# All eight chunks of the causal depthwise convolution on VectorE, and one more value block ahead of the mean

## The chip, the cores and the metric

The kernel runs on one core of a Trainium2 chip, in float32 throughout. The metric is device time in microseconds (us); three executions of the kernel before took 2156.77, 2160.80 and 2161.74 us, median 2160.8. Engines: TensorE (PE, with its weight loads as PEld), VectorE (DVE), ScalarE (ACT), GpSimd (POOL) and SyncE (SP), which starts the weight transfers.

## The reference, cut to what matters

The program is a chain: a first block (attention, a linear recurrence, 32 routed experts), then a second block of two layers. The change lies in layer 1 of the second block. `h` has 256 tokens and 1024 channels, `mem` 256 tokens and 1024 channels.

```
def conv_module(xn, w_in, b_in, dw_w, dw_b, ln_g, ln_b, w_out):
    h = xn @ w_in + b_in
    a, gate = jnp.split(h, 2, axis=-1)
    h = a * jax.nn.sigmoid(gate)
    h = lax.conv_general_dilated(                       # 31 taps, each channel by itself
        h, dw_w[:, None, :], window_strides=(1,), padding=[(CONV_WIDTH - 1, 0)],
        dimension_numbers=('NWC', 'WIO', 'NWC'), feature_group_count=D_CONV) + dw_b
    h = jax.nn.silu(layernorm(h, ln_g, ln_b))           # mean and variance over 1024 channels
    return h @ w_out

def cross_attn(hn, memn, wq, wk, wv, q_gain, k_gain, wo):
    q = rmsnorm((hn @ wq).reshape(bsz, t_len, C_HEADS, C_HEAD_DIM), q_gain)
    k = rmsnorm((memn @ wk).reshape(bsz, m_len, C_HEADS, C_HEAD_DIM), k_gain)
    v = (memn @ wv).reshape(bsz, m_len, C_HEADS, C_HEAD_DIM)
    ...                                                 # softmax attention, then @ wo

# second_block, for l in (0, 1):
    h = h + (mixer_ab if l == 0 else conv_module)(rmsnorm(h, norm_mix[l]), ...)
    h = h + cross_attn(rmsnorm(h, norm_cross[l]), rmsnorm(mem, norm_mem[l]), ...)
    h = h + swiglu(rmsnorm(h, norm_ffn[l]), ...)
```

Keys and values of the memory don't depend on `h`, so they can be computed anywhere ahead of the cross attention of their layer.

## The kernel before, in words

Each engine runs a program of its own, written out by hand in the order in which it stands; engines meet in named semaphores (`wait_ge(S[...], n)`). Activations lie with channels on the 128 partitions: 8 chunks (`c`) of 128 channels by 256 tokens. Weights come as a stream of 1 MB units through a ring of 12 slots (SP refills a slot when TensorE has counted its unit in `units_done`). A "unit" on TensorE is 16 matmul instructions (32 in the trace's counts, which show each float32 matmul as two) of 128x256, made by `stationary` (L424). Banks are the 8 banks of TensorE's output memory.

The stage around the change, in TensorE's order:

1. `conv_in`: 8 units, each giving a chunk's value and gate halves in bank `j % 4`. ACT takes the sigmoid of the gate (`conv_sig`), DVE multiplies (`gated`, L2094, counted in `hp_ready`) into `hp`, which has 30 columns of padding on the left.
2. The convolution. On DVE a chunk is one scaling (L2107) and 30 multiply-and-add instructions (L2110), each on 128x256 and each dependent on the one before of the same chunk. Chunks are interleaved in groups, (0, 1), (2, 3), (4, 5, 6), so that neighbours in the queue don't depend on each other; every 16th step is followed by a `gated` of a further chunk until all eight are done. Chunk 7 (`ON_PE`) is done on TensorE: ACT writes 31 diagonal matrices (`tap`, 64x64 folded), TensorE multiplies them with shifted views of `hp` (L1103, 62 matmuls), ACT copies one bank (`crossed`), TensorE joins both (L1112) and ACT adds the bias.
3. `ck1`: 4 units for the second memory's keys, each with a sum of squares (`key_sums`, L634). `xg` holds the normalized memory then, which POOL reads back from DRAM (L406).
4. `cv1`: the second memory's values in four blocks `values(1, i, bank)` (L576), two blocks here.
5. The layer norm, which alternates with the rest: L1134 sums all chunks of `hc` over channels (mean), DVE subtracts it (L2128) and ACT squares (`lnsq_ready`), the third value block stands between; L1141 sums the squares, and the fourth value block stands behind it. ACT takes the root (`std`), DVE the reciprocal (L2130) and the scaling (L2132), ACT the sigmoid, DVE the product into `yc` (L2136).
6. `conv_out` (L424 on `B`) needs `yc`, chunk by chunk; then cross attention and the feed-forward part of layer 1, to the end of the program.

Of the kernel before, what the change touches and what calls it, by code (L numbers as in the profile page):

```python
# [32 lines left out]
TAPS = 31  # L33
# [13 lines left out]
AT = {}  # L47
# [99 lines left out]
def build(nc, x, mem, stream, vecs, tables, moe_b, b_down, w_router, b_router, mem_kv, out):  # L147

    with ExitStack() as ctx:
# [10 lines left out]
        xg = sb("xg", [P, C, T])  # L160
# [30 lines left out]
        def V(name, i=0, n=1):  # L191
            return vec[:, VAT[name] + i:VAT[name] + i + n]

        def tb(name):
            return tab[:, TAT[name]:TAT[name] + dict(TABLES)[name]]

        def reg(a, *shape, rows=P):
            n = int(np.prod(shape))
            v = B[0:rows, a:a + n]
            if len(shape) == 2:  # L200
                return v.rearrange("p (a b) -> p a b", a=shape[0])
            if len(shape) == 3:
# [75 lines left out]
        def held(i, a):  # L278
# [14 lines left out]
        ON_PE = (7,)
        NDIAG = 17
        fold = reg(7000, 64)
        diag = reg(7064, NDIAG, 64)
        crossed = csg[:, 0, :]

        GATE_BANKS = (4, 5, 6, 7, 0, 1, 4, 5)

# [16 lines left out]
            dqk_ready dsq_ready dstat_mm dstd_ready drot_mm dqn_ready dv_ready u_ready pooled_ready pool_mix  # L317
            msq_ready mstat_mm mstd_ready memn_ready ck_raw cksq_ready kstd_ready krec_ready kb_mm kn_ready
            cv_ready k_spilled v_spilled kv_back mem_back ksum_mm cq_raw cqsq_ready cqstat_mm cqstd_ready
            f_sig f_h conv_sig hp_ready diag_ready dwc_mm cross_ready hc_pe hc_dve lnsum_mm lnd_ready lnsq_ready  # L320
            lnstd_ready lnz_ready lnsig_ready yc_ready out_stored""".split()
        S = {n: sem(n) for n in names}
        moe_sem_names = """sel_ready selg_ready selT_mm selT_ready xa_mm xgt_ready xs_mm xs_ready y_mm y_ready
# [86 lines left out]
        def _(pe):  # L410
# [6 lines left out]
            def stationary(u, dst, rhs, ready=None, after=None):  # L417

                await_unit(u)
                for m in range(2):  # L420
                    for k in range(C):
                        if ready is not None and m == 0:
                            pe.wait_ge(ready[0], ready[1] + k // ready[2] + 1)
                        mm = pe.matmul(dst[:, m, :], tile(u, m * C + k), rhs[:, k, :], start=(k == 0),  # L424
                                       stop=(k == C - 1))
                        if after is not None and (m, k) in after:
                            after[m, k]()
                mm.then_inc(S["units_done"], 1)
# [661 lines left out]
            for j in range(8):  # L1090
# [3 lines left out]
                    first_unit(5, AT["conv_in"], two(0))  # L1094
                else:
                    stationary(AT["conv_in"] + j, two(j % 4), xn, normed(5) if j == 1 else None)
            c = ON_PE[0]
            pe.wait_ge(S["hp_ready"], c + 1)
            halves = slice(0, 64), slice(64, P)
            for t in range(TAPS):  # L1100
                pe.wait_ge(S["diag_ready"], t + 1)
                for h in range(2):
                    mm = pe.matmul(PS[4 + t % 2][halves[(h + t) % 2], 0:T], diag[halves[h], t % NDIAG, :],  # L1103
                                   hp[halves[h], c, t:t + T], start=(t < 2), stop=(t == TAPS - 2),
                                   skip_group_check=True)
                mm.then_inc(S["dwc_mm"], 1)

            def join_classes():

                pe.wait_ge(S["cross_ready"], 1)  # L1110
                for h in range(2):
                    mm = pe.matmul(PS[4][halves[h], 0:T], tb("ident")[:, halves[1 - h]], crossed,  # L1112
                                   start=False, stop=True, skip_group_check=True)
                mm.then_inc(S["dwc_mm"], 1)

            pe.wait_ge(S["mem_back"], 32)
            for j in range(4):
                if j >= 2:
                    pe.wait_ge(S["ck_raw"], 4 + j - 1)
                stationary(AT["ck1"] + j, two(2 + j % 2), xg)  # L1120
                if j == 0:
                    join_classes()
                if j:
                    key_sums(1, j - 1, 5, 2 * j - 2)
            key_sums(1, 3, 5, 6)

            for i in range(2):
                values(1, i, 6 + i)
            for i, c in enumerate((0, 1, 2, 3) + ON_PE + (4, 5, 6)):
                if c in ON_PE:  # L1130
                    pe.wait_ge(S["hc_pe"], ON_PE.index(c) + 1)
                else:
                    pe.wait_ge(S["hc_dve"], c + 1)
                mm = pe.matmul(PS[0][:, 0:T], tb("ones"), hc[:, c, :], start=(i == 0), stop=(i == C - 1))  # L1134
            mm.then_inc(S["lnsum_mm"], 1)
            pe.wait_ge(S["cv_ready"], 4 + 1)
            values(1, 2, 6)
            for j in range(4):
                pe.wait_ge(S["lnsq_ready"], j + 1)
                for c in (2 * j, 2 * j + 1):  # L1140
                    mm = pe.matmul(PS[1][:, 0:T], tb("ones"), sq[:, c, :], start=(c == 0), stop=(c == C - 1))  # L1141
            mm.then_inc(S["lnsum_mm"], 1)
            pe.wait_ge(S["cv_ready"], 4 + 2)
            values(1, 3, 7)

            def spread_keys_again():
                pe.wait_ge(S["cv_ready"], 8)
# [11 lines left out]
        def _(act):  # L1159
            chain = Chain(act, S["act_chain"])  # L1160

            def f(out_, in_, fn, **kw):
                return act.activation(out_, in_, fn, **kw)  # L1163
# [349 lines left out]
            ffn(0)  # L1513
            norm(5)

            for h in range(2):
                chain.mark(f(fold[64 * h:64 * (h + 1), :], tb("ident")[64 * h:64 * (h + 1), 64 * h:64 * (h + 1)], ACT.Copy))

            def tap(t):
                f(diag[:, t % NDIAG, :], fold, ACT.Copy, scale=V("dw", ON_PE[0] * TAPS + t))\  # L1520
                    .then_inc(S["diag_ready"], 1)

            for j in range(8):
                if j == 2:
                    chain.settle()
                for t in range(3 * j - 6, min(3 * j - 3, NDIAG)):
                    if j >= 2:
                        tap(t)
                if j == 0:
                    await_first(5)  # L1530
                else:
                    act.wait_ge(S["units_done"], AT["conv_in"] + j + 1)
                if j >= 2:
                    act.wait_ge(S["hp_ready"], j - 1)
                f(csg[:, j % 2, :], two(j % 4)[:, 1, :] if j else un[:, 1, :], ACT.Sigmoid, bias=V("cin_b", 8 + j))\
                    .then_inc(S["conv_sig"], 1)
            for t in range(NDIAG, TAPS):
                act.wait_ge(S["dwc_mm"], t - NDIAG + 1)
                tap(t)
            act.wait_ge(S["dwc_mm"], TAPS - 1)  # L1540
            act.wait_ge(S["hp_ready"], C)
            f(crossed, PS[5][:, 0:T], ACT.Copy).then_inc(S["cross_ready"], 1)
            key_chunk(1, 0, 2)
            act.wait_ge(S["dwc_mm"], TAPS + 1)
            f(hc[:, ON_PE[0], :], PS[4][:, 0:T], ACT.Identity, bias=V("dw_b", ON_PE[0])).then_inc(S["hc_pe"], 1)
            for j in range(1, 4):
                key_chunk(1, j, 2 + j % 2)
            for i in range(2):
                copy_values(1, i, 6 + i)
            for j in range(4):  # L1550
                act.wait_ge(S["lnd_ready"], j + 1)
                f(sq[:, 2 * j:2 * j + 2, :], hc[:, 2 * j:2 * j + 2, :], ACT.Square).then_inc(S["lnsq_ready"], 1)
# [4 lines left out]
            for c in range(C):  # L1557
                act.wait_ge(S["lnz_ready"], c + 1)
                f(sq[:, c, :], hc[:, c, :], ACT.Sigmoid, bias=V("ln_b", c)).then_inc(S["lnsig_ready"], 1)
            for i in range(2, 4):  # L1560
                copy_values(1, i, 6 + i % 2)
            norm(6)
            cross(1)
            norm(7)
# [4 lines left out]
        def _(dve):  # L1569
# [528 lines left out]
            gated(1)  # L2098
            steps, gates = 0, 2
            last = {}  # L2100
            for group in ((0, 1), (2, 3), (4, 5, 6)):
                for t in range(TAPS):
                    for c in group:
                        w = V("dw", c * TAPS + t)
                        if t == 0:
                            dve.wait_ge(S["hp_ready"], c + 1)
                            mark(ts(hc[:, c, :], hp[:, c, 0:T], w, V("dw_b", c), ALU.mult, ALU.add))  # L2107
                        else:
                            dve.wait_ge(S["dve_chain"], last[c])
                            o = stt(hc[:, c, :], hp[:, c, t:t + T], w, hc[:, c, :], ALU.mult, ALU.add)  # L2110
                            if t < TAPS - 1:
                                mark(o)
                            else:
                                o.then_inc(S["hc_dve"], 1)
                        last[c] = chain.n
                        steps += 1
                        if steps % 16 == 0 and gates < C:
                            gated(gates)
                            gates += 1
            assert gates == C  # L2120

            dve.wait_ge(S["lnsum_mm"], 1)
            dve.wait_ge(S["hc_dve"], 7)
            dve.wait_ge(S["hc_pe"], 1)
            link(ts(rinv[:, 0:T], PS[0][:, 0:T], 1.0 / D, None, ALU.mult))
            for j in range(4):
                pair = hc[:, 2 * j:2 * j + 2, :]
# [203 lines left out]
```

## Time and profile before

| | |
|---|---|
| median of 3 executions | 2160.8 us (2156.77 to 2161.74) |
| the profiled execution's own time | 2162.02 us |
| its span, first to last instruction | 2160.2 us |
| mean granted TensorE clock (1.0 is 2.4 GHz) | 0.991 |
| busy: PE, PEld, DVE, ACT | 2077.1, 1310.0, 569.1, 398.1 us |
| HBM | 260 GB/s over the span |

The profiled execution took 1.2 us more than the median of the three runs. A difference in the middle of the program is a difference in the end only where nothing later absorbs it; the busy shares alone don't tell that. The stage of the change lies between 1680 and 1850 us from the span's start.

### The profile page before, as it was taken

The numbers are of one execution on the slowest core, as the hardware profiler recorded it, in microseconds if no ns is written. First come the engines' busy times: TensorE is split into PE (matmuls) and PEld (weight loads), VectorE is DVE, ScalarE is ACT, GpSimd is POOL, SyncE is SP. The second block draws the span as 40 slices with busy tenths as digits, with TensorE's granted clock in tenths as the row PEclk, the third lists the DMA queues.
The fourth block names the chain that finished last, engine by engine and source line by source line (L and its number), as shares of the span: only waits on it lengthen the run. The fifth ranks groups of instructions, "written<-read, shape, count | busy, mean of one in ns | idle before, by whom it ended". The sixth has DMA issues, their size and how long they took to land. (4 is left out here: it accounts for less than half of the span.)

```text
span 2160.2 us, 26271 instructions
## 1 busy us (share of the span) xinstructions
PE 2077.1 (96%) x9730; PEld 1310.0 (61%) x9731; DVE 569.1 (26%) x1247; ACT 398.1 (18%) x769; POOL 6.1 (0%) x23
## 2 busy tenths in 40 slices
PE   8999999999999999999999899999999999999999
PEld 7678333333343343333333677878888886888888
DVE  4633111111111111111111366221000794220001
ACT  3431121211212111222111122220000222210000
POOL 0000000000000000000000000000000000000000
PEclk9998899999999999999999899999999999999999
DMA  8254799999989988999999733524444433324420
GB/s 319 80 189 169 291 422 422 421 422 422 406 343 412 422 368 347 422 422 422 422 422 422 284 112 115 195 79 155 147 148 154 169 123 117 117 99 155 156 78 20
DMA packets 78301, 562.24 MB, mean 260 GB/s; under 512 B 8832, under 2 KB 9216, under 8 KB 10144
## 3 DMA queue, kind: packets, MB, share of 16 engines
q1 hardware_dynamic: 77328, 554.94, 64.7%
q0 software_dynamic: 912, 6.42, 0.7%
q8 instruction: 46, 0.75, 0.1%
q14 instruction: 15, 0.12, 0.0%
HBM read 557.14 MB, written 4.19 MB: 260 GB/s over the span
## 5 line engine op out<-in xcount | busy, mean ns | idle before, releaser
L424 PE MATMUL bank<-xn,ring 128*128 128x256 f32 x2144 | 469.5, 380 | 5.6 <-DVE xn L1614 5.0
L771 PE MATMUL bank<-ring,B 128*64 128x512 f32 x1920 | 431.9, 599 | 22.4 <-DMA ring<-in_stream 20.3
L424 PEld LDWEIGHTS bank<-xn,ring 128*128 128x128 f32 x2144 | 407.4, 190 | 64.8 <-issue 9.7
L1163 ACT ACTIVATE B<-bank 128x512 f32<-128x512 f32 (+3 forms) x294 | 152.7, 530 | 1211.9 <-PE bank L424 424.2
L771 PEld LDWEIGHTS bank<-ring,B 128*64 128x64 f32 x1920 | 131.1, 137 | 301.1 <-issue 229.9
L790 PE MATMUL bank<-ring,B 128*64 128x512 f32 x960 | 212.6, 596 | 0.0
L1080 PE MATMUL bank<-B,ring 128*128 128x256 f32 x704 | 155.2, 379 | 0.0
L1080 PEld LDWEIGHTS bank<-B,ring 128*128 128x128 f32 x704 | 134.1, 190 | 17.9
L790 PEld LDWEIGHTS bank<-ring,B 128*64 128x64 f32 x960 | 66.3, 137 | 124.9 <-issue 124.9
L1897 DVE TENSOR_TENSOR B<-bank,mbias 128x512 f32<-128x512 f32 x34 | 23.5, 691 | 406.2 <-PE bank L756 406.2
L424 PE MATMUL bank<-xg,ring 128*128 128x256 f32 x416 | 99.1, 394 | 9.7 <-DMA ring<-in_stream 9.7
L424 PEld LDWEIGHTS bank<-xg,ring 128*128 128x128 f32 x416 | 80.5, 198 | 21.4 <-issue 10.7
L1881 DVE TENSOR_SCALAR B<-B 128x128 f32<-128x128 f32 x66 | 15.9, 283 | 266.6 <-PE bank L712 266.6
L424 PE MATMUL bank<-B,ring 128*128 128x256 f32 x384 | 83.7, 380 | 1.4 <-ACT B L1163 1.4
L2110 DVE SCALAR_TENSOR_TENSOR B<-B,vec 128x256 f32<-128x256 f32 x210 | 83.8, 474 | 0.0
L2073 DVE TENSOR_TENSOR B<-bank,B 128x512 f32<-128x512 f32 x20 | 13.8, 692 | 259.8 <-ACT B L1163 259.8
L1163 ACT ACT_TABLE_LOAD x58 | 74.4, 1283 | 32.7 <-issue 31.6
L424 PEld LDWEIGHTS bank<-B,ring 128*128 128x128 f32 x384 | 72.9, 190 | 12.2 <-ACT B L1163 2.2
L742 PE MATMUL bank<-B 64*128 64x256 f32 x528 | 74.1, 401 | 0.7 <-DVEq L1924 0.7
L724 PE MATMUL bank<-B 128*64 128x512 f32 x280 | 69.6, 619 | 4.1 <-DVE B L1870 4.1
L742 PEld LDWEIGHTS bank<-B 64*128 64x128 f32 x528 | 45.9, 186 | 34.8 <-issue 31.0
L820 PE MATMUL bank<-ring,B 128*128 128x512 f32 x128 | 55.8, 594 | 1.7 <-ACT B L1163 1.7
(309 smaller groups left out, 1488.8 us busy)
## 6 DMA issues: line engine op xcount, KB each, us to landing
ring<-in_stream SPq DMA_DIRECT2D x524, 1024.0 KB, 15.8
mem_kv<-ring POOLq DMA_DIRECT2D x2, 1024.0 KB, 7.1
B<-mem_kv POOLq DMA_DIRECT2D x2, 1024.0 KB, 6.4
xT<-in_x SPq DMA_DIRECT2D x1, 1024.0 KB, 5.0
ring<-in_mem SPq DMA_DIRECT2D x1, 1024.0 KB, 17.9
mem_kv<-xg POOLq DMA_DIRECT2D x1, 1024.0 KB, 4.2
xg<-mem_kv POOLq DMA_DIRECT2D x1, 1024.0 KB, 5.1
out_y<-xT SPq DMA_DIRECT2D x4, 256.0 KB, 2.3
```

The costliest lines, as they stand in the source:

```text
L424: mm = pe.matmul(dst[:, m, :], tile(u, m * C + k), rhs[:, k, :], start=(k == 0), stop=(k == C - 1))
L724: mm = pe.matmul(PS[4][NARROW * h:NARROW * (h + 1), :], sel[:, tk, NARROW * h:NARROW * (h + 1)], xtok[:, tk, at:at + 512], start=(tk == 0) ...
L742: pe.matmul(PS[c // 2][:, (c % 2) * T:(c % 2 + 1) * T], yS[rows, (c % 4) * P:(c % 4 + 1) * P], selgT[rows, :], start=False, stop=False, sk ...
L771: mm = pe.matmul(PS[4 + kind][NARROW * h:NARROW * (h + 1), :], xs[:, k % 4, NARROW * (k // 4):NARROW * (k // 4 + 1)], ring[:, expert_slot( ...
L790: mm = pe.matmul(PS[6][NARROW * h:NARROW * (h + 1), :], hT[0][:, f % 4, NARROW * (f // 4):NARROW * (f // 4 + 1)], ring[:, expert_slot(j), ...
L820: mm = pe.matmul(PS[4 + kind][:, :], xw[:, k, :], ring[:, expert_slot(j), D * kk + 512 * w:D * kk + 512 * (w + 1)], start=(k == 0), stop=( ...
L1080: mm = pe.matmul(PS[m // 2][:, (m % 2) * T:(m % 2 + 1) * T], tile(u, kk * C + m), fh[g % 2][:, kk, :], start=(g == 0 and kk == 0 and m % 2 ...
L1163: return act.activation(out_, in_, fn, **kw)
L1881: last = ts(selg[:, tk, :], sel[:, tk, :], G[:, tk, bass.ds(e, 1)], None, ALU.mult)
L1897: step.link(tt(cast(ge), cast(PS[6][:, :]), spread(bias[0]), ALU.add))
L2073: link(tt(fs[g % 2][:, :, :], gb, fs[g % 2][:, :, :], ALU.mult))
L2110: o = stt(hc[:, c, :], hp[:, c, t:t + T], w, hc[:, c, :], ALU.mult, ALU.add)
```

## The change

Chunk 7 goes to DVE. The groups of the convolution become (0, 1), (2, 3), (4, 5), (6, 7). ACT's taps, its copy `crossed` and its bias pass, and TensorE's L1103 and L1112 go. The keys' banks change from 2 and 3 to 0 and 1, which needs a wait for `gated` of chunks 4 and 5 (`hp_ready` 5 and 6). The third value block moves ahead of the mean's sum, and the fourth from behind the sum of squares to between the two sums; nothing stands behind the sum of squares any more. ACT's copy of the third block moves likewise.

```diff
@@ TensorE
-            c = ON_PE[0]
-            pe.wait_ge(S["hp_ready"], c + 1)
-            halves = slice(0, 64), slice(64, P)
-            for t in range(TAPS):
-                pe.wait_ge(S["diag_ready"], t + 1)
-                for h in range(2):
-                    mm = pe.matmul(PS[4 + t % 2][halves[(h + t) % 2], 0:T], diag[halves[h], t % NDIAG, :],
-                                   hp[halves[h], c, t:t + T], start=(t < 2), stop=(t == TAPS - 2),
-                                   skip_group_check=True)
-                mm.then_inc(S["dwc_mm"], 1)
...
             pe.wait_ge(S["mem_back"], 32)
             for j in range(4):
                 if j >= 2:
                     pe.wait_ge(S["ck_raw"], 4 + j - 1)
-                stationary(AT["ck1"] + j, two(2 + j % 2), xg)
-                if j == 0:
-                    join_classes()
+                else:
+                    pe.wait_ge(S["hp_ready"], 5 + j)
+                stationary(AT["ck1"] + j, two(j % 2), xg)
                 if j:
                     key_sums(1, j - 1, 5, 2 * j - 2)
             key_sums(1, 3, 5, 6)
 
-            for i in range(2):
-                values(1, i, 6 + i)
-            for i, c in enumerate((0, 1, 2, 3) + ON_PE + (4, 5, 6)):
...
+            for i in range(3):
+                if i == 2:
+                    pe.wait_ge(S["cv_ready"], 4 + 1)
+                values(1, i, 6 + i % 2)
+            for c in range(C):
+                pe.wait_ge(S["hc_dve"], c + 1)
+                mm = pe.matmul(PS[0][:, 0:T], tb("ones"), hc[:, c, :], start=(c == 0), stop=(c == C - 1))
             mm.then_inc(S["lnsum_mm"], 1)
-            pe.wait_ge(S["cv_ready"], 4 + 1)
-            values(1, 2, 6)
+            pe.wait_ge(S["cv_ready"], 4 + 2)
+            values(1, 3, 7)
             for j in range(4):
                 pe.wait_ge(S["lnsq_ready"], j + 1)
                 for c in (2 * j, 2 * j + 1):
                     mm = pe.matmul(PS[1][:, 0:T], tb("ones"), sq[:, c, :], start=(c == 0), stop=(c == C - 1))
             mm.then_inc(S["lnsum_mm"], 1)
-            pe.wait_ge(S["cv_ready"], 4 + 2)
-            values(1, 3, 7)
@@ ScalarE
...
-            key_chunk(1, 0, 2)
-            act.wait_ge(S["dwc_mm"], TAPS + 1)
-            f(hc[:, ON_PE[0], :], PS[4][:, 0:T], ACT.Identity, bias=V("dw_b", ON_PE[0])).then_inc(S["hc_pe"], 1)
-            for j in range(1, 4):
-                key_chunk(1, j, 2 + j % 2)
-            for i in range(2):
-                copy_values(1, i, 6 + i)
+            for j in range(4):
+                key_chunk(1, j, j % 2)
+            for i in range(3):
+                copy_values(1, i, 6 + i % 2)
...
-            for i in range(2, 4):
-                copy_values(1, i, 6 + i % 2)
+            copy_values(1, 3, 7)
@@ VectorE
-            for group in ((0, 1), (2, 3), (4, 5, 6)):
+            for group in ((0, 1), (2, 3), (4, 5), (6, 7)):
...
-            dve.wait_ge(S["hc_dve"], 7)
-            dve.wait_ge(S["hc_pe"], 1)
+            dve.wait_ge(S["hc_dve"], 8)
```

TensorE's queue before, from the last unit of `conv_in` (L424 on `xn`) to the first of `conv_out` (L424 on `B`); L1134 is the mean's sum, L1141 the sum of squares:

```order
L424 MATMUL bank<-xn,ring 128x256 x112
L1103 MATMUL bank<-B 64x256 x62
L424 MATMUL bank<-xg,ring 128x256 x16
L1112 MATMUL bank<-B,tab 64x256 x2
L424 MATMUL bank<-xg,ring 128x256 x16
L634 MATMUL bank<-tab,tsq 128x1 x4
L424 MATMUL bank<-xg,ring 128x256 x16
L634 MATMUL bank<-tab,tsq 128x1 x4
L424 MATMUL bank<-xg,ring 128x256 x16
L634 MATMUL bank<-tab,tsq 128x1 x8
L576 MATMUL bank<-ring,xg 128x512 x16
L1134 MATMUL bank<-B,tab 128x256 x8
```

The same place in the changed kernel, where L419, L629, L571 and L1109 are the lines that were L424, L634, L576 and L1134:

```order
L419 MATMUL bank<-xn,ring 128x256 x112
L419 MATMUL bank<-xg,ring 128x256 x32
L629 MATMUL bank<-tab,tsq 128x1 x4
L419 MATMUL bank<-xg,ring 128x256 x16
L629 MATMUL bank<-tab,tsq 128x1 x4
L419 MATMUL bank<-xg,ring 128x256 x16
L629 MATMUL bank<-tab,tsq 128x1 x8
L571 MATMUL bank<-ring,xg 128x512 x24
L1109 MATMUL bank<-B,tab 128x256 x8
L571 MATMUL bank<-ring,xg 128x512 x8
L1116 MATMUL bank<-sq,tab 128x256 x8
L419 MATMUL bank<-B,ring 128x256 x16
```

The 62 and the 2 matmuls of chunk 7 are gone, three value blocks (x24) stand ahead of the mean's sum, and between the sum of squares (L1116) and `conv_out` stands nothing.

DVE's queue before, the end of the convolution, with the waits of each row; L2125 is the first instruction that uses the mean:

```order
L2110 SCALAR_TENSOR_TENSOR B<-B,vec 128x256 [waits dve_chain] x28
L2107 TENSOR_SCALAR B<-B,vec 128x256 [waits hp_ready] x3
L2110 SCALAR_TENSOR_TENSOR B<-B,vec 128x256 [waits dve_chain] x90
L2125 TENSOR_SCALAR rinv<-bank 128x256 [waits hc_pe,hc_dve,lnsum_mm]
L2128 TENSOR_TENSOR B<-B,rinv 128x512 [waits dve_chain]
```

The same in the changed kernel, where L2061, L2058 and L2075 were L2110, L2107 and L2125:

```order
L2061 SCALAR_TENSOR_TENSOR B<-B,vec 128x256 [waits dve_chain] x28
L2058 TENSOR_SCALAR B<-B,vec 128x256 [waits hp_ready] x2
L2061 SCALAR_TENSOR_TENSOR B<-B,vec 128x256 [waits dve_chain] x60
L2058 TENSOR_SCALAR B<-B,vec 128x256 [waits hp_ready] x2
L2061 SCALAR_TENSOR_TENSOR B<-B,vec 128x256 [waits dve_chain] x60
L2075 TENSOR_SCALAR rinv<-bank 128x256 [waits hc_dve,lnsum_mm]
```

The queue is the same up to the row x28; behind it 93 instructions have become 124, in two groups of two chunks instead of one of three.

## Rows read from the trace of the kernel before

**Rows 1.** The page's first part: busy time, share, instructions by engine.

```profile
PE 2077.1 (96%) x9730; PEld 1310.0 (61%) x9731; DVE 569.1 (26%) x1247; ACT 398.1 (18%) x769; POOL 6.1 (0%) x23
```

**Rows 2.** Timeline of TensorE's matmuls: start, us, operation, idle before.

```profile
1689.76 48.59 PE L424 MATMUL bank<-xn,ring 128*128 128x256 f32 x224 [0.93 <-DVE xn L1614]
1739.42 7.13 PE L1103 MATMUL bank<-B 64*64 64x256 f32 x124 [1.08 <-DVE B L2094]
1746.48 7.17 PE L424 MATMUL bank<-xg,ring 128*128 128x256 f32 x32
1753.58 0.65 PE L1112 MATMUL bank<-B,tab 128*64 128x256 f32 x4
1754.17 7.17 PE L424 MATMUL bank<-xg,ring 128*128 128x256 f32 x32
...
1778.54 13.98 PE L576 MATMUL bank<-ring,xg 128*128 128x512 f32 x32
1792.36 3.62 PE L1134 MATMUL bank<-B,tab 128*128 128x256 f32 x16
1795.81 7.03 PE L576 MATMUL bank<-ring,xg 128*128 128x512 f32 x16
1802.68 3.62 PE L1141 MATMUL bank<-sq,tab 128*128 128x256 f32 x16
1806.13 7.03 PE L576 MATMUL bank<-ring,xg 128*128 128x512 f32 x16
1813.00 7.07 PE L424 MATMUL bank<-B,ring 128*128 128x256 f32 x32
```

**Rows 3.** Timeline of DVE.

```profile
1732.38 6.42 DVE L2110 SCALAR_TENSOR_TENSOR B<-B,vec 128x256 f32<-128x256 f32 x16
...
1750.37 1.05 DVE L2107 TENSOR_SCALAR B<-B,vec 128x256 f32<-128x256 f32 x3
1751.34 35.72 DVE L2110 SCALAR_TENSOR_TENSOR B<-B,vec 128x256 f32<-128x256 f32 x90
1796.01 0.42 DVE L2125 TENSOR_SCALAR rinv<-bank 128x256 f32<-128x256 f32 x1 [8.96 <-PE bank L1134]
...
1806.84 1.75 DVE L2130 RECIPROCAL rinv<-std 128x256 f32<-128x256 f32 x1 [7.87 <-ACT std L1163]
...
1811.80 3.25 DVE L2136 SCALAR_TENSOR_TENSOR B<-B,vec,sq 128x256 f32<-128x256 f32 x8
```

**Rows 4.** Timeline of ACT.

```profile
1740.12 3.45 ACT L1163 ACTIVATE B<-B,vec 128x64 f32<-128x64 f32 x14 [1.27 <-PE bank L1103]
...
1797.19 2.43 ACT L1163 ACTIVATE sq<-B 128x512 f32<-128x512 f32 x4 [4.04 <-DVE B L2128]
```

**Rows 5.** Stretch: length, PE, PEld, DVE, ACT, POOL busy, clock, DMA share, GB/s.

```profile
1740.00:1780.00 40.00, 40.00 (x288) 33.27 (x281) 40.00 (x103) 9.50 (x28) 0.00 (x0) 1.00 0.33 117
```

**Rows 6.** TensorE's timeline around two earlier spells of idle time.

```profile
161.49 1.74 PE L653 MATMUL bank<-pT,B 128*128 128x256 f32 x4 [2.01 <-ACT pT L1163]
...
164.76 2.07 PE L653 MATMUL bank<-pT,B 128*128 128x256 f32 x4 [0.69 <-ACT pT L1163]
...
217.55 3.68 PE L724 MATMUL bank<-B 128*64 128x512 f32 x8 [4.12 <-DVE B L1870]
...
225.03 16.47 PE L771 MATMUL bank<-ring,B 128*64 128x512 f32 x64 [1.99 <-issue]
...
254.85 13.95 PE L771 MATMUL bank<-ring,B 128*64 128x512 f32 x64
```

**Rows 7.** Stretches around the same spells, columns as in rows 5.

```profile
168.00:170.00 2.00, 2.00 (x9) 1.72 (x8) 0.00 (x0) 0.34 (x1) 0.00 (x0) 0.83 0.00 0
214.00:216.00 2.00, 0.00 (x0) 0.00 (x0) 1.05 (x6) 0.00 (x0) 0.00 (x0) 1.00 1.05 438
216.00:218.00 2.00, 0.45 (x2) 0.30 (x4) 1.66 (x6) 0.00 (x0) 0.00 (x0) 0.62 0.58 242
230.00:232.00 2.00, 2.00 (x12) 0.68 (x10) 0.00 (x0) 0.00 (x0) 0.00 (x0) 0.97 0.24 33
```

More of the change, by code:

```diff
@@ L292, in build @@
         csg = reg(6400, 2, T)
[L293 to L297, printed above, removed]
         GATE_BANKS = (4, 5, 6, 7, 0, 1, 4, 5)
@@ L319, in build @@
             cv_ready k_spilled v_spilled kv_back mem_back ksum_mm cq_raw cqsq_ready cqstat_mm cqstd_ready
-            f_sig f_h conv_sig hp_ready diag_ready dwc_mm cross_ready hc_pe hc_dve lnsum_mm lnd_ready lnsq_ready
+            f_sig f_h conv_sig hp_ready diag_ready hc_dve lnsum_mm lnd_ready lnsq_ready
             lnstd_ready lnz_ready lnsig_ready yc_ready out_stored""".split()
@@ L1096, in _ @@
                     stationary(AT["conv_in"] + j, two(j % 4), xn, normed(5) if j == 1 else None)
-            c = ON_PE[0]
-            pe.wait_ge(S["hp_ready"], c + 1)
-            halves = slice(0, 64), slice(64, P)
-            for t in range(TAPS):
-                pe.wait_ge(S["diag_ready"], t + 1)
-                for h in range(2):
-                    mm = pe.matmul(PS[4 + t % 2][halves[(h + t) % 2], 0:T], diag[halves[h], t % NDIAG, :],
-                                   hp[halves[h], c, t:t + T], start=(t < 2), stop=(t == TAPS - 2),
-                                   skip_group_check=True)
-                mm.then_inc(S["dwc_mm"], 1)
[L1108 to L1114, printed above, removed]
             pe.wait_ge(S["mem_back"], 32)
@@ L1125, in _ @@
             key_sums(1, 3, 5, 6)
-            for i in range(2):
-                values(1, i, 6 + i)
-            for i, c in enumerate((0, 1, 2, 3) + ON_PE + (4, 5, 6)):
[L1130 to L1134, printed above, removed]
+            for i in range(3):
[5 more added lines that the diff above has]
+                mm = pe.matmul(PS[0][:, 0:T], tb("ones"), hc[:, c, :], start=(c == 0), stop=(c == C - 1))
             mm.then_inc(S["lnsum_mm"], 1)
-            pe.wait_ge(S["cv_ready"], 4 + 1)
-            values(1, 2, 6)
+            pe.wait_ge(S["cv_ready"], 4 + 2)
+            values(1, 3, 7)
             for j in range(4):
@@ L1514, in _ @@
             norm(5)
[L1516 to L1521, printed above, removed]
-            for j in range(8):
[L1524 to L1528, printed above, removed]
+            for j in range(8):
                 if j == 0:
@@ L1536, in _ @@
                     .then_inc(S["conv_sig"], 1)
[L1537 to L1542, printed above, removed]
-            key_chunk(1, 0, 2)
-            act.wait_ge(S["dwc_mm"], TAPS + 1)
-            f(hc[:, ON_PE[0], :], PS[4][:, 0:T], ACT.Identity, bias=V("dw_b", ON_PE[0])).then_inc(S["hc_pe"], 1)
-            for j in range(1, 4):
-                key_chunk(1, j, 2 + j % 2)
-            for i in range(2):
-                copy_values(1, i, 6 + i)
+            for j in range(4):
+                key_chunk(1, j, j % 2)
+            for i in range(3):
+                copy_values(1, i, 6 + i % 2)
             for j in range(4):
```

## The prediction

> **What bounds the kernel now.** I read first the page's busy shares: TensorE is busy 96% of the span, DVE 26%, ACT 18% [rows 1]. So the end moves with TensorE unless something else holds it, and the question is what TensorE gains and where it must newly wait. Next the timeline of TensorE through the stage [rows 2]: the reader is to see that from the start of the chunk-7 convolution (1739.42) to `conv_out` (1813.00) it is never idle, and that each wait of the layer norm is covered by a value block. Third the timeline of DVE [rows 3]: its convolution ends at 1787.06 (1751.34 + 35.72) and it then sits idle for 8.96 us until TensorE's sum is there. That is the slack which the added chunk can use up. Fourth ACT [rows 4], which waits nearly everywhere here. The clock is at its upper level, 2.4 GHz, in this stage, and DMA is busy at 0.33 [rows 5]; the ring is ahead, so a unit that TensorE wants some us earlier has landed.
>
> **What TensorE gets rid of.** `conv_in` is seven units from 1689.76; the busy time of 48.59 includes some 0.17 us of the last matmul's drain, so the next instruction could start at about 1738.2, a pitch of 6.92 us a unit. Today the first key unit starts at 1746.48 [rows 2]: 8.3 us lie in the wait of 1.08 and the 62 matmuls of L1103. L1112 takes another 0.59 (1753.58 to 1754.17), and the unit ahead of it loses about 0.1 at the switch from the small tiles. Together 9.0 us. The stretch from the first key unit to the values (1746.48 to 1778.54, 32.06) shrinks to 31.4 and now runs from 1738.2 to 1769.55.
>
> The new waits ahead of the first two key units cost nothing: they are for `gated` of chunks 4 and 5, which stand in DVE's queue in front of those of chunks 6 and 7, and the latter's, today the condition for L1103 to start, is met at 1739.4 [rows 2]. Chunk 5 is two gates of 16 steps earlier, some 13 us (6.42 a block of 16, [rows 3]). The reload of `xg` is issued once the first unit of `conv_in` is counted, seven units or 48 us ahead of the keys; it would have to take that long to matter. ACT's 31 taps lie in its idle time today, the last 14 take 3.45 us [rows 4]; nobody gets anything for them. The banks change without another wait that decides.
>
> **What DVE gets.** 31 instructions more, one L2107 and 30 L2110. The pitch is what counts, not the single duration: the row of 90 gives 35.72 / 90 = 0.397 us, the row of 16 from a group of two chunks 0.401 with its last instruction's tail [rows 3]; without tails both come to 0.396. So a group of two is not slower than one of three. L2107 has a pitch of 0.97 / 3 = 0.32 (1750.37 to 1751.34). The rest of the convolution from 1750.37 is now 4 x 0.323 + 120 x 0.396 + 0.08 = 48.9 us: chunk 7 is ready at 1799.26 and chunk 6 at 1798.86, against 1787.06 today, 12.2 us later.
>
> **First new wait.** TensorE does three value blocks (3 x 6.87 from rows 2, 1795.81 + 6.87 = 1802.68) from 1769.55 and is through at 1790.2; six of the eight chunk sums at 0.43 (3.45 / 8) bring it to 1792.8, and there it stops until 1798.9: idle 6.1 us. The last two sums are issued by 1799.76. Then the fourth block to 1806.6, under which DVE and ACT do the subtraction and the squares: these need from 1796.01 to 1799.62, 3.6 us [rows 3, 4], well inside 6.87. The sum of squares is issued by 1810.1 (another 3.45).
>
> **Second new wait.** Today the fourth block lies over the tail of the norm. The first product `yc` is ready at 1811.80 + 0.48 = 1812.28, which is 6.15 us behind the point where TensorE has issued the sum of squares (1806.13); the block lasts 6.87, so today it hides that wait with 0.7 to spare. With nothing behind the sum `conv_out` starts 6.2 us after it: 1816.3. Later products come at 0.40 a chunk (3.25 / 8) and TensorE takes a chunk in 0.43, so it doesn't stumble again. The block's copy on ACT stands behind the sigmoids and has nearly 7 us until the keys' scales need it.
>
> At an unchanged clock the stage ends at 1816.3 instead of 1813.0: 3.3 us later. The arithmetic in short: 9.0 less work on TensorE, against idle spells of 6.1 and 6.2. Behind it everything hangs on TensorE as before, so the 3.3 go through to the end.
>
> **The clock.** The stage has had no idle spell on TensorE over 1.08 us; it would get two of 6. What this trace shows of such spells: TensorE was idle 4.12 us ahead of 217.55 [rows 6], and the granted clock, still 1.00 up to 216.0, was 0.62 on average over the next two us [rows 7], which is a fall to one half (1.2 GHz) at about 216.5, 3.1 us into the idle. A spell of 2.01 us with little work around it ahead of 161.49 had the same effect. The clock came back at about 168.7 and 230.1 (0.83 and 0.97 of their two us), that is 3.9 us after dense work had begun at 164.76 and 5.1 us after 225.03 [rows 6, 7]. The price can be read: the 64 matmuls from 225.03 took 16.47 us, the same 64 from 254.85 took 13.95, so 2.5 us lost. For the value block and for `conv_out`, which are dense from their first matmul, I take the mean of 3.9 and 5.1 at half rate, a loss of 2.25 us each, 4.5 together. From below the bound is nothing; from above 6.3 each, half of the 12.6 us from 217.55 to 230.1, had all of that been dense work. I keep both ends for the range, though the upper one belongs to scattered work.
>
> The Trainium skill's page "TensorE: Matmul & The Clock Gate", section "HAM oscillation — how this bites in real kernels", speaks against this change in the same way: a wait that is long enough lets the gate throttle the array again, and the burst behind it starts cold. The trace agrees in its fall ahead of 217.55. By a reading without that rule the sum would be 3.3 us, by the rule it is more.
>
> The sum: 3.3 + 4.5 = 7.8 us. The profiled execution took 2162.02 us, 1.2 more than the median; on its own time that makes 2169.8, on the median of 2160.8 it makes 2168.6. Two medians of a few runs can be told apart here by about 0.2%, 4.3 us.
>
> **The rivals.** (a) The clock falls in one of the two spells only, or twice at half the price: 3.3 + 2.25 = 5.6, 2166.4. For it speaks that 6 us are two spells with different work ahead of them; against it that 4.12 us were enough. (b) The clock holds in both: 3.3 us, 2164.1, no change by the bound above. The wait of 1.08 us ahead of L1103 left the clock at 1.00 [rows 2, 5], but these spells are nearly six times as long. (c) Not slower: DVE gets through the convolution faster once TensorE's L1103 and ACT's taps no longer read the same buffers. It decides at a pitch of 0.37 us in place of 0.396: then chunk 7 is ready by 1796.0, 3.3 us earlier, and at an even clock the stage ends as today. If the pitch fell to 0.34, the first spell would vanish (sums through at 1793.7, `conv_out` at 1810.2), 2.8 us faster, or 0.5 faster with the clock's 2.25 for the second spell: 2158.0 to 2160.3. Against it: the pitch is the same 0.396 over the stretch after 1753, where L1103 and the taps were over, as before it. (d) The clock stays down longer than in the dense cases, some 4.4 us lost each time: 12.2 us, 2173.0.
>
> **How the numbers follow.** Forecast (both spells, about 2.25 each) 0.66; (a) 0.13; (b) 0.10; (c) 0.04; (d) 0.07. The forecast's own range is 2166 to 2171.5, from 1 us more or less for the clock and 1.5 for the runs' spread. The range for 8 in 10 takes in most of (a) and a part of (b) and (d): 2164 to 2172.8. Slower by over 0.2%: the forecast, (d) and most of (a), less what the runs' spread (5 us from lowest to highest) takes away, 0.82. Within 0.2%: (b), the rest of (a), a piece of (c), 0.14. Faster 0.04.
>
> **What would show it.** TensorE's timeline: the first key unit starts about 8.3 us earlier relative to `conv_in`; idle 6 us within the eight sums, put down to DVE; idle 6 us ahead of `conv_out`, put down to DVE; clock 0.5 behind each for 3 to 6 us, with the fourth value block and the first unit of `conv_out` at some 8 to 9 us instead of 6.9. DVE: 62 instructions a group at the same pitch, convolution from first to last 12.2 us longer, its idle time ahead of the mean below 1.5 us instead of 8.96. What would make it wrong: granted clock 1.00 in both spells, a changed pitch on DVE, a wait ahead of the first keys, or later idle time on TensorE that shrinks and gives part back.

## The result, and the profile after

| | before | after |
|---|---|---|
| median (six executions each) | 2161.52 us | 2169.0 us (2164.82 to 2170.56) |
| ratio | | 1.0036, 95% interval 1.0022 to 1.0050 |
| the profiled execution's own time | 2162.02 us | 2164.82 us |
| the stage in the profiled execution | 162.36 us | 170.86 us |

The change made the kernel slower by 0.36%, which is 7.8 us with an interval from 4.8 to 10.8; the two medians lie 7.5 us apart. 2168.6 was predicted, with a chance of 0.82 on slower by over 0.2%.

"The stage" is here and below the time from TensorE's first row of `conv_in` on `xn` to its first row of the layer's queries on `xn`: 1689.76 to 1852.12 before, 1684.13 to 1854.99 after. The two profiled executions differ by 2.8 us in their own times but by 8.5 us in the stage, since after had reached it 5.6 us earlier. Of that head start 4.6 us are there already far ahead of the change, where both programs are the same: the first expert's 64 matmuls start at 220.43 after and at 225.03 before [rows 6], and over 160 to 180 us the mean clock was 1.00 after and 0.83 before (its stretch at 168 to 170 is in [rows 7]). Whoever compares two single executions here must compare the stage and not the span.

TensorE's timeline after, in the columns of [rows 2]:

```profile
1684.13 48.58 PE L419 MATMUL bank<-xn,ring 128*128 128x256 f32 x224 [0.93 <-DVE xn L1565]
1732.56 13.98 PE L419 MATMUL bank<-xg,ring 128*128 128x256 f32 x64
...
1763.73 20.85 PE L571 MATMUL bank<-ring,xg 128*128 128x512 f32 x48
1784.42 2.75 PE L1109 MATMUL bank<-B,tab 128*128 128x256 f32 x12
1793.29 2.07 PE L1109 MATMUL bank<-B,tab 128*128 128x256 f32 x4 [6.12 <-DVE B L2061]
1795.15 8.69 PE L571 MATMUL bank<-ring,xg 128*128 128x512 f32 x16
1803.68 3.62 PE L1116 MATMUL bank<-sq,tab 128*128 128x256 f32 x16
1813.43 9.88 PE L419 MATMUL bank<-B,ring 128*128 128x256 f32 x32 [6.13 <-DVE B L2086]
1823.14 1.95 PE L620 MATMUL bank<-tab,ksum 128*128 128x128 f32 x16
...
1854.99 7.14 PE L419 MATMUL bank<-xn,ring 128*128 128x256 f32 x32 [0.93 <-DVE xn L1565]
```

Read it against [rows 2]. The rows of 7.13 and 0.65 us (chunk 7) are gone, the keys start 48.43 us behind `conv_in` instead of 56.72. Then come two spells that weren't there: 6.12 us inside the mean's sum, waiting for DVE's convolution, and 6.13 us ahead of `conv_out`, waiting for the product. And behind each of them a row with the same work as before lasts longer: the fourth block 8.69 instead of 7.03, the first unit of `conv_out` 9.88 instead of 7.07.

DVE's timeline after:

```profile
1744.75 0.73 DVE L2058 TENSOR_SCALAR B<-B,vec 128x256 f32<-128x256 f32 x2
1745.40 23.84 DVE L2061 SCALAR_TENSOR_TENSOR B<-B,vec 128x256 f32<-128x256 f32 x60
1769.15 0.73 DVE L2058 TENSOR_SCALAR B<-B,vec 128x256 f32<-128x256 f32 x2
1769.80 23.83 DVE L2061 SCALAR_TENSOR_TENSOR B<-B,vec 128x256 f32<-128x256 f32 x60
1795.40 0.42 DVE L2075 TENSOR_SCALAR rinv<-bank 128x256 f32<-128x256 f32 x1 [1.77 <-PE bank L1109]
```

The two groups of 62 take 48.88 us (1744.75 to 1793.63) at the old pitch of 0.396 us. DVE's idle time ahead of the mean has shrunk from 8.96 [rows 3] to 1.77 us: the slack is used up, and DVE is what TensorE waits for.

The stretches around both spells, columns as in [rows 5]; the clock is the third number from the right:

```profile
1790.00:1792.00 2.00, 0.00 (x0) 0.00 (x0) 2.00 (x7) 0.00 (x0) 0.00 (x0) 0.92 0.00 0
1792.00:1794.00 2.00, 0.71 (x2) 0.63 (x3) 1.63 (x5) 0.00 (x0) 0.00 (x0) 0.50 0.00 0
1798.00:1800.00 2.00, 2.00 (x5) 0.80 (x5) 0.35 (x1) 1.98 (x3) 0.00 (x0) 0.88 0.30 41
1810.00:1812.00 2.00, 0.00 (x0) 0.00 (x0) 2.00 (x6) 1.85 (x5) 0.00 (x0) 1.00 0.30 127
1812.00:1814.00 2.00, 0.57 (x2) 0.51 (x3) 2.00 (x7) 1.93 (x5) 0.00 (x0) 0.54 0.00 0
1818.00:1820.00 2.00, 2.00 (x9) 1.68 (x8) 0.00 (x0) 0.00 (x0) 0.00 (x0) 0.76 0.00 0
```

A mean of 0.92 over 2 us is 0.32 us at half: the clock fell at about 1791.7 and, by the same reckoning, came back at 1798.5; it fell again at 1812.2 and came back at 1819.0. The spells began at 1787.2 (1793.29 - 6.12) and 1807.3, so both falls come late in them, 4.5 and 4.9 us in, and the first 5.2 and 5.5 us of the work behind (from 1793.29 and from 1813.43) ran at half rate.

### The profile page after: what moved, and what is told of

Read it like the earlier page. It is cut to its first block and busy times, and to the rows that moved or that the text cites. A ratio compares the mean times of both kernels' runs of the same rounds, so it can differ in the third digit from the quotient of the medians.

```text
span 2163.0 us, 26010 instructions
## 1 busy us (share of the span) xinstructions
PE 2070.8 (96%) x9602; PEld 1303.5 (60%) x9603; DVE 581.1 (27%) x1278; ACT 389.6 (18%) x734; POOL 6.1 (0%) x23
## 5 line engine op out<-in xcount | busy, mean ns | idle before, releaser
L419 PE MATMUL bank<-xn,ring 128*128 128x256 f32 x2144 | 469.4, 379 | 5.2 <-DVE xn L1565 4.6
L419 PEld LDWEIGHTS bank<-xn,ring 128*128 128x128 f32 x2144 | 406.6, 190 | 65.3 <-issue 9.4
L419 PE MATMUL bank<-xg,ring 128*128 128x256 f32 x416 | 97.9, 390 | 10.3 <-DMA ring<-in_stream 10.3
L2061 DVE SCALAR_TENSOR_TENSOR B<-B,vec 128x256 f32<-128x256 f32 x240 | 95.7, 476 | 0.0
L419 PE MATMUL bank<-B,ring 128*128 128x256 f32 x384 | 86.6, 388 | 7.5 <-DVE B L2086 6.1
L419 PEld LDWEIGHTS bank<-xg,ring 128*128 128x128 f32 x416 | 80.0, 196 | 21.3 <-issue 10.6
L419 PEld LDWEIGHTS bank<-B,ring 128*128 128x128 f32 x384 | 74.5, 195 | 19.2 <-issue 6.5
L2024 DVE TENSOR_TENSOR B<-bank,B 128x512 f32<-128x512 f32 x20 | 13.8, 691 | 259.8 <-ACT B L1136 259.8
```

## The experiments

All are compared by the stage in their own profile, each from one execution; every kernel but `chunk_on_pool` and `blocks_alone` (1.30) has, like after, a wait of 0.93 us at the stage's end where before has 1.29, so differences of some tenths mean little. The ratio compares all executions of a kernel with those of the kernel before that ran beside them, with its 95% interval; it isn't exactly the quotient of the medians. There were 6 to 12 executions of each.

| kernel | chunk 7 on | value blocks around the sums | idle spells | stage | ratio |
|---|---|---|---|---|---|
| before | TensorE | 2, mean, 1, squares, 1 | none over 1.3 | 162.36 | 1 |
| after | DVE | 3, mean, 1, squares, 0 | 6.12, 6.13 | 170.86 | 1.0036 (1.0022 to 1.0050) |
| blocks_alone | TensorE | 3, mean, 1, squares, 0 | 6.13 | 170.12 | 1.0043 (1.0028 to 1.0059) |
| chunk_alone | DVE | 2, mean, 1, squares, 1 | 12.99 | 168.40 | 1.0028 (1.0016 to 1.0040) |
| fill_both | DVE | as after, spells filled | 0.95, 0.95 | 165.57 | 1.0006 (0.9996 to 1.0016) |
| short_last_pair | DVE, 16 steps less | as after | 6.13 | 161.22 | 0.9991 (0.9975 to 1.0006) |
| fourth_last | DVE | 3, mean, 0, squares, 1 | 6.11, 1.90 | 164.35 | 1.0015 (1.0000 to 1.0029) |
| fourth_last_filled | DVE | same, spells filled | 0.94, 0.18 | 161.36 | 0.9991 (0.9979 to 1.0003) |
| split_chunk | both, 18 and 13 taps | as before | none over 1.1 | 159.07 | 0.9978 (0.9961 to 0.9996) |
| chunk_on_pool | GpSimd | as before | 21.98 | 177.87 | 1.0057 (1.0040 to 1.0074) |

### One part of the change at a time

`blocks_alone`: the kernel before with only the blocks moved.

```diff
-            for i in range(2):
-                values(1, i, 6 + i)
+            for i in range(3):
+                if i == 2:
+                    pe.wait_ge(S["cv_ready"], 4 + 1)
+                values(1, i, 6 + i % 2)
             ...                                 # mean's sum
-            pe.wait_ge(S["cv_ready"], 4 + 1)
-            values(1, 2, 6)
+            pe.wait_ge(S["cv_ready"], 4 + 2)
+            values(1, 3, 7)
             ...                                 # sum of squares
-            pe.wait_ge(S["cv_ready"], 4 + 2)
-            values(1, 3, 7)
```

ACT's copy of the third block moves with it.

> Chunk 7 stays on TensorE (L1103, L1112 and ACT's taps as before); only the value blocks move as in the change: three ahead of the mean, the fourth between the sums, nothing behind the sum of squares. The stage (from the second unit of conv_in to the second unit of the next layer's queries) lasted 162.4 us before and 170.9 after. My theory, that the uncovered tail of the norm costs 6.2 us of idle time and the cold clock behind it some 2.8: idle 6.1 us ahead of conv_out, no idle time in the mean's sum, stage 162.4 + 6.2 + 2.8 = 171.3, 9 us slower than before, so the moved block alone would cost as much as the whole change. Rival, that the whole loss comes from DVE's longer convolution and the tail is filled by something else: stage 162 to 163.

```profile
1804.02 3.62 PE L1136 MATMUL bank<-B,tab 128*128 128x256 f32 x16
...
1824.09 8.54 PE L424 MATMUL bank<-B,ring 128*128 128x256 f32 x32 [6.13 <-DVE B L2135]
```

The mean's sum runs without a wait, the spell of 6.13 us ahead of `conv_out` is there, and the stage is 170.1. That is 1.2 less than expected, and all of it is the clock: the first unit of `conv_out` lost 1.5 us here (8.54 against 7.07), not 2.8. The rival of 162 to 163 falls. The moved block by itself costs 7.8 us, nearly as much as the whole change (8.5).

`chunk_alone`: the changed kernel with the blocks put back.

```diff
-            for i in range(3):
-                if i == 2:
-                    pe.wait_ge(S["cv_ready"], 4 + 1)
-                values(1, i, 6 + i % 2)
+            for i in range(2):
+                values(1, i, 6 + i)
             ...                                 # mean's sum, c = 0 to 7, each waits for hc_dve
-            pe.wait_ge(S["cv_ready"], 4 + 2)
-            values(1, 3, 7)
+            pe.wait_ge(S["cv_ready"], 4 + 1)
+            values(1, 2, 6)
             ...                                 # sum of squares
+            pe.wait_ge(S["cv_ready"], 4 + 2)
+            values(1, 3, 7)
```

ACT's copy of the third block moves back with it.

> All eight chunks on DVE, but the value blocks as in the kernel before: two ahead of the mean, one between the sums, one behind the sum of squares. My theory: the convolution ends 12.2 us later, TensorE gets to the seventh chunk sum 9.0 us earlier than before, so it idles 12.9 us there; the tail is covered again; clock down once, 2.7 us lost. Stage 162.4 + 4.0 + 2.7 = 169.1. Rival, that the chunk itself is free on DVE (it has 8.96 us of idle time, TensorE saves 9.0) and only the moved block costs: stage at or below 162.4.

```profile
1782.85 2.75 PE L1107 MATMUL bank<-B,tab 128*128 128x256 f32 x12
1798.59 2.07 PE L1107 MATMUL bank<-B,tab 128*128 128x256 f32 x4 [12.99 <-DVE B L2062]
1800.45 8.46 PE L571 MATMUL bank<-ring,xg 128*128 128x512 f32 x16
...
1819.07 7.07 PE L419 MATMUL bank<-B,ring 128*128 128x256 f32 x32
```

One spell of 12.99 us (12.9 expected), the tail covered, `conv_out` at full rate. 168.4 against 169.1. The chunk isn't free on DVE: it costs 6 us in this order. The two halves lose 7.8 and 6.0 us, which would make 13.8 if they added up; together they make 8.5. The block that leaves the tail open fills half of the spell that the chunk makes: 12.99 less its 6.87 us is the 6.12 of after.

### The clock by itself

`fill_both`: unread matmuls in the spells.

```diff
+            def keep_busy(n):
+                for _ in range(n):
+                    pe.matmul(PS[2][:, 0:T], tb("ones"), xg[:, 0, :], start=True, stop=True)
             for c in range(C):
+                if c == 6:
+                    keep_busy(12)
                 pe.wait_ge(S["hc_dve"], c + 1)
             ...                                 # sum of squares
+            keep_busy(12)
```

> The changed kernel with 12 more matmuls of 128x256 (5.2 us) whose result nobody reads, ahead of the seventh chunk sum, and 12 more ahead of conv_out: both lie inside the idle spells of 6.1 us. If the loss behind the spells is the granted clock and nothing else, the clock stays at 1.00 through the stage, the fourth value block and the first unit of conv_out fall back to 6.9 us, and the stage lasts 170.9 - 5.5 = 165.4. Rival, that the slow start after a wait has another cause (operands, bank, refetch): stage 170.9 as before the filling. If the fill itself were on the path: above 171.

```profile
1791.96 5.34 PE L1105 MATMUL bank<-xg,tab 128*128 128x256 f32 x24
1798.26 1.13 PE L1115 MATMUL bank<-B,tab 128*128 128x256 f32 x4 [0.95 <-DVE B L2068]
1799.22 7.03 PE L571 MATMUL bank<-ring,xg 128*128 128x512 f32 x16
1806.09 3.62 PE L1122 MATMUL bank<-sq,tab 128*128 128x256 f32 x16
1809.54 5.34 PE L1105 MATMUL bank<-xg,tab 128*128 128x256 f32 x24
1815.84 7.14 PE L419 MATMUL bank<-B,ring 128*128 128x256 f32 x32 [0.95 <-DVE B L2093]
```

Its stretches:

```profile
1790.00:1800.00 10.00, 9.05 (x40) 7.28 (x39) 9.14 (x24) 0.17 (x1) 0.00 (x0) 1.00 0.00 0
1810.00:1820.00 10.00, 9.05 (x42) 7.68 (x41) 8.29 (x18) 5.44 (x12) 0.00 (x0) 1.00 0.33 138
```

The waits end when they ended before (1798.26 is 109.2 us behind the stage's start, 1793.29 was 109.2), the granted clock is 1.00, and both slow rows are back at 7.03 and 7.14. The stage went from 170.9 to 165.6, 5.3 of the expected 5.5 us, and the ratio to 1.0006, against 1.0036 for the change, with intervals that don't touch. Work that computes nothing made the kernel faster, since beyond the waits only the clock was lost there: half of the 5.2 and 5.5 us at half rate is 2.6 and 2.8 us, about what was lost behind the two spells.

### Does DVE's end hold the first spell?

`short_last_pair`: 8 taps each left out of chunks 6 and 7.

```diff
+                        if c >= 6 and 15 <= t < 23:
+                            continue
```

> The changed kernel with 8 of 31 taps left out of chunks 6 and 7 each (taps 15 to 22 are missing from the result): DVE's convolution ends 16 x 0.396 = 6.3 us earlier, which is about when TensorE gets to the seventh chunk sum. My theory says that the first spell and the cold clock behind it go (6.1 + 2.7 us) and the second stays as it is (6.1 idle, 1.5 to 2.8 for the clock): stage 170.9 - 8.8 = 162.1. Rival, that the two losses are not additive, since the clock's fall in the second spell depends on the first, or since something other than DVE's end holds the seventh sum: stage 165 or more.

```profile
1783.39 3.66 PE L1109 MATMUL bank<-B,tab 128*128 128x256 f32 x16
1786.88 7.03 PE L571 MATMUL bank<-ring,xg 128*128 128x512 f32 x16
1793.75 3.62 PE L1116 MATMUL bank<-sq,tab 128*128 128x256 f32 x16
1803.49 9.15 PE L419 MATMUL bank<-B,ring 128*128 128x256 f32 x32 [6.13 <-DVE B L2088]
```

The first spell is gone and so is the slow row behind it; the second is as it was. 161.2 against 162.1 expected, 0.7 of it from a milder clock (9.15 instead of 9.88). Within the change the two losses do add: the stage is 9.6 us shorter, of which 8.8 went with the first spell. With DVE's end moved forward the seventh sum waits for nothing, so it was DVE's end alone that held it.

### Is there an order in which eight chunks on DVE pay?

`fourth_last` and, with 12 and 4 unread matmuls in its spells, `fourth_last_filled`:

```diff
             mm.then_inc(S["lnsum_mm"], 1)       # mean
-            pe.wait_ge(S["cv_ready"], 4 + 2)
-            values(1, 3, 7)
             ...                                 # sum of squares
             mm.then_inc(S["lnsum_mm"], 1)
+            pe.wait_ge(S["cv_ready"], 4 + 2)
+            values(1, 3, 7)
```

> The changed kernel with its fourth value block behind the sum of squares, as in the kernel before, and nothing between the two sums. The tail of 6.2 us is covered again; in its place TensorE waits 2 us for the first squares and has a first spell of 6.1 as before. Its waits: 6.1 ahead of the seventh sum, about 2 ahead of the sum of squares, none ahead of conv_out. Clock down once, for longer than behind one spell, since the work behind it is broken: 2.7 to 3.5 us lost. Stage 163.5 to 164.5, against 170.9 for the change and 162.4 before. Rival, that what covers what doesn't matter since the same blocks are done: 170.9.

> As fourth_last, with 12 unread matmuls (5.2 us) ahead of the seventh sum and 4 (1.7 us) ahead of the sum of squares. If the clock is all that is lost beyond the waits, it stays at 1.00 and the stage lasts 161.1, 1.3 us less than before the change: all eight chunks on DVE would then be worth it. Rival, that the fills don't hold the clock or delay the sums: 163.5 or more.

`fourth_last`:

```profile
1792.75 2.08 PE L1109 MATMUL bank<-B,tab 128*128 128x256 f32 x4 [6.11 <-DVE B L2061]
1796.73 5.77 PE L1114 MATMUL bank<-sq,tab 128*128 128x256 f32 x16 [1.90 <-ACT sq L1136]
1802.33 7.03 PE L571 MATMUL bank<-ring,xg 128*128 128x512 f32 x16
1809.20 7.07 PE L419 MATMUL bank<-B,ring 128*128 128x256 f32 x32
```

`fourth_last_filled`:

```profile
1799.97 1.13 PE L1115 MATMUL bank<-B,tab 128*128 128x256 f32 x4 [0.94 <-DVE B L2068]
1803.01 3.72 PE L1121 MATMUL bank<-sq,tab 128*128 128x256 f32 x16 [0.18 <-ACT sq L1143]
1806.56 7.03 PE L571 MATMUL bank<-ring,xg 128*128 128x512 f32 x16
```

164.4 and 161.4, both as expected (163.5 to 164.5, and 161.1). The place of the one block is worth 6.5 us. 4.2 of them are the wait that it leaves open, 1.90 us for the squares instead of 6.13 for the tail. The rest is the clock, which fell once instead of twice: 3.1 us lost (2.08 and 5.77 against 1.13 and 3.62) instead of 5.5. With the clock held, eight chunks on DVE come out 1.0 us shorter than before in the stage; the medians can't tell that from no change.

### A version that beats both

`split_chunk`: chunk 7 divided by taps, so that both engines are through together.

```diff
+        PE_TAPS = 18
-            for t in range(TAPS):               # TensorE, L1103
+            for t in range(PE_TAPS):            # its last matmul's stop flag moves likewise
...
-            for group in ((0, 1), (2, 3), (4, 5, 6)):
+            for group in ((0, 1), (2, 3), (4, 5, 6, 7)):
                 for t in range(TAPS):
                     for c in group:
+                        if c in ON_PE and t < PE_TAPS:
+                            continue            # at t == PE_TAPS it waits for hc_pe
```

> The kernel before with chunk 7 divided by taps: TensorE does taps 0 to 17 (36 instead of 62 matmuls), DVE adds the other 13 in one group with chunks 4, 5 and 6; value blocks as before. TensorE saves 13 x 0.23 = 3.0 us; DVE ends 13 x 0.396 = 5.1 us later, at 1792.2 on the old scale, which is when TensorE is ready for the last chunk sum (1792.4). No idle spell over 1 us, clock 1.00, stage 159.4, 3.0 us faster than before (0.14%). Rival, that DVE's pitch rises in a group of four or its slack was not real: 162.4 or more.

```profile
1739.43 4.12 PE L1104 MATMUL bank<-B 64*64 64x256 f32 x72 [1.08 <-DVE B L2092]
...
1789.36 3.71 PE L1132 MATMUL bank<-B,tab 128*128 128x256 f32 x16
1792.90 7.03 PE L577 MATMUL bank<-ring,xg 128*128 128x512 f32 x16
...
1810.09 7.07 PE L425 MATMUL bank<-B,ring 128*128 128x256 f32 x32
```

DVE's last rows:

```profile
1751.35 40.86 DVE L2113 SCALAR_TENSOR_TENSOR B<-B,vec 128x256 f32<-128x256 f32 x103
1793.11 0.42 DVE L2127 TENSOR_SCALAR rinv<-bank 128x256 f32<-128x256 f32 x1 [0.90 <-PE bank L1132]
```

3.0 us went from L1103, and TensorE never waits for DVE longer than 0.1 us in the sums (3.71 against 3.62). The pitch in a group of four is 40.86 / 103 = 0.397. The stage is 159.1, 3.3 us shorter than before: `conv_out` starts 2.9 us sooner behind the stage's start, as expected, and the rest is the shorter wait at the stage's end. The ratio is 0.9978 and its interval lies just below 1 (0.9961 to 0.9996).

### GpSimd instead

`chunk_on_pool`: 31 multiplications and 30 additions on GpSimd, blocks and DVE's groups as before.

```diff
+            def product(t):
+                chain.mark(pool.tensor_scalar(prod[:, t % 2, :], hp[:, 7, t:t + T], V("dw", 7 * TAPS + t), None, ALU.mult))
+            ...
+            for t in range(1, TAPS):
+                if t < TAPS - 1:
+                    product(t + 1)
+                o = pool.tensor_tensor(hc[:, 7, :], hc[:, 7, :], prod[:, t % 2, :], ALU.add)
```

> Chunk 7 neither on TensorE nor on DVE but on GpSimd, which is idle here: 31 multiplications into two buffers and 30 additions, value blocks as in the kernel before, DVE's groups (0, 1), (2, 3), (4, 5, 6) as before. It can start when the eighth gate is done (some 50 us after conv_in's start) and has 48 us until DVE is through. No row shows GpSimd's price for such an instruction. 
GpSimd's timeline, then DVE's, then the second half of TensorE's sum for the mean:

```profile
1748.05 0.83 POOL L415 TENSOR_TENSOR B<-B 128x256 f32<-128x256 f32 x1
...
1749.92 0.84 POOL L415 TENSOR_TENSOR B<-B 128x256 f32<-128x256 f32 x1
...
1800.76 1.70 POOL L415 TENSOR_TENSOR B<-B 128x256 f32<-128x256 f32 x2
```

```profile
1737.24 6.41 DVE L2081 SCALAR_TENSOR_TENSOR B<-B,vec 128x256 f32<-128x256 f32 x16
...
1744.15 16.29 DVE L2081 SCALAR_TENSOR_TENSOR B<-B,vec 128x256 f32<-128x256 f32 x28
...
1762.03 50.61 DVE L2081 SCALAR_TENSOR_TENSOR B<-B,vec 128x256 f32<-128x256 f32 x90
```

```profile
1811.90 3.78 PE L1126 MATMUL bank<-B,tab 128*128 128x256 f32 x8 [21.98 <-DVE B L2081]
```

The conditions of both rivals came true, but only the second decided. A tap took 1.87 us (1748.05 to 1749.92), so GpSimd was through with chunk 7 at 1802.5 (1800.76 + 1.70), 58 us after its start at 1744.35. DVE's pitch was 0.396 up to 1743.7 and 0.58 from the moment GpSimd started (16.29 / 28). The row of 90 holds both rates: 65 of its instructions ran while GpSimd worked, at a pitch of 0.63 (1762.03 to 1802.7), and the last 25 after GpSimd had ended, at 0.396 again. So DVE's convolution ended at 1812.6, 68.5 us behind 1744.15, where it took 47.8 before, and TensorE's sum waited for DVE, not for GpSimd. By an estimate from these rows, DVE at its old pitch would have ended at 1792 (1744.15 + 47.8), and GpSimd's 1802.5 would have been the later end. The stage is 177.9. The engine that was asked to help slowed the one it was to relieve.

## Why the prediction was right, point by point

- Bound: TensorE, with DVE's slack as the thing that the chunk would use. Right; the slack of 8.96 was 1.77 afterwards, 0.83 in `fill_both`, and `split_chunk` shows that 5.1 us of it could be had without harm.
- What TensorE gets rid of: 9.0 us. The keys started 8.29 us sooner and their stretch was 31.17 us in place of 32.06 (31.4 predicted): 9.2.
- DVE's 31 instructions at the pitch of the rows: 48.9 us predicted for the last 124, 48.88 measured. DVE's idle time ahead of the mean was to be below 1.5 and was 1.77: the last two sums, for which it waits, ran at half rate, which the prediction left out; with the clock held it was 0.83. Rival (c), a pitch that falls once other readers are gone, found nothing: 0.396 in all kernels without GpSimd.
- First wait: 6.1 predicted, 6.12 measured. `short_last_pair` took away its cause and it went.
- Second wait: 6.2 predicted, 6.13 measured here and in `blocks_alone` and `short_last_pair`. The 6.87 us block had hidden it, and `fourth_last` hid it again.
- Clock: the mechanism is right and its size was too low in this execution. 2 x 2.25 = 4.5 us were put in; the fourth block and the last two sums took 10.39 us (1793.29 to 1803.68) instead of 0.86 + 6.87, 2.7 more, and the first unit of `conv_out` 9.71 instead of 6.90, 2.8 more: 5.5 in all, of which `fill_both` gave 5.3 back. So 0.5 us a spell was missing, and the first unit of `conv_out` took 9.88, beyond the 8 to 9 forecast.
- Why that size varies: 2.25 is the mean of the four cases of a 6.1 us spell ahead of dense work: 1.5 us were lost in `blocks_alone`, 2.1 in `short_last_pair`, 2.7 and 2.8 in after. They go with the place of the fall: it came 2.2, 3.4, 4.5 and 4.9 us into the spell, and the later it came, the more dense work ran at half rate (2.8, 4.1, 5.2 and 5.5 us). For the first two this follows, as above, from a mean clock of 0.78 over 1819 to 1821 and 0.52 over 1825 to 1827, with the spell beginning at 1818.0, and of 0.93 over 1799 to 1801 and 0.86 over 1807 to 1809, with the spell beginning at 1797.4. The prediction took the time at half rate from two older cases and didn't ask where in the spell the clock falls. Why it fell where it did the runs don't show.
- The Trainium skill's rule on the array throttled again after long waits ("TensorE: Matmul & The Clock Gate", section "HAM oscillation — how this bites in real kernels") was borne out by after and by `fill_both`. Where a wait can't be avoided, the fills show that unread matmuls keep the granted clock at 1.00.
- The sum without the clock: 3.3 us predicted. Measured 8.5 - 5.5 = 3.0, with a wait ahead of the queries that was 0.36 us shorter (0.93 against 1.29, for a reason that the runs don't show), so 3.4. The loss passed to the end in full: the layer's queries start 2.87 us later after than before (1854.99 against 1852.12), and the two executions' own times differ by 2.80.
- The total: 7.8 us predicted, and the ratio says 7.8, the medians 7.5. That it fits so closely is in part luck. The profiled executions differ by 8.5 in the stage, and the interval, 4.8 to 10.8 us, would have fitted a clock term of anything between 1.5 and 7.5 us as well. What supports the terms is the timeline, not the total.
- What the prediction didn't ask: which half of the change costs. It treated the two waits as two prices of one change. They are exchangeable in part: the chunk alone costs 6.0 us and the moved block alone 7.8, but both together 8.5.

## What to carry to other kernels

When an engine's slack is to be used, compare its new end with the time at which the bound engine will then arrive, which the same change makes earlier; the slack of 8.96 us was really 8.96 less what TensorE gained. A block of independent work between two dependent steps is worth the length of the wait that it covers: look at every place where it could stand and leave the shortest wait open (2 us for the squares, not 6.2 for the tail). Where an idle spell of several us can't be avoided on TensorE, some matmuls that nobody reads keep the clock up without delaying anything (12 of them in each spell gave 5.3 us back), and dividing a piece of work until both engines end together avoids the spell.

## What the runs showed of the hardware that had not been expected

- GpSimd working on 128x256 float32 tiles raised DVE's pitch for multiply-and-add on other tiles of the same size from 0.396 to between 0.58 and 0.63 us, with single instructions up to 0.949 us where 0.475 is usual, and the pitch was 0.396 again once GpSimd had ended. In the other kernels, with TensorE, ACT and DMA at work beside it, it stayed at 0.396. The Trainium skill, page "GPSIMD Engine Reference", section "8. Key points", says that GpSimd contends with VectorE instructions that have two inputs in SBUF; each of these has two, and the trace agrees.
- The loss behind a spell of 6.1 us varied from 1.5 to 2.8 us between kernels, and behind the spells of 12.99 and 21.98 us it was no more (2.4: 8.46 + 2.07 against 7.03 + 1.13; and 2.6: 3.78 + 7.74 against 1.89 + 7.03). In these cases the price was paid per fall of the clock, not by the length of the wait.
